# States' buffers in the mixer's row buffer, and context blocks turned through the products' banks

**Profile.** One profiled execution on the slowest core, in us unless ns is written; L12 is line 12 of the kernel. 1 busy time (PEld: TensorE's weight loads), 2 busy tenths in 40 slices (PEclk: granted clock), 3 DMA queues, 4 the chain that ended last, 5 costly groups with the idle time before them and its releaser, 6 DMA issues. The chain is left out here.

```text
span 2397.1 us, 39278 instructions
## 1 busy us (share of the span) xinstructions
PE 2179.7 (91%) x15542; PEld 2013.8 (84%) x15542; DVE 1349.8 (56%) x2096; ACT 992.6 (41%) x1713; POOL 166.2 (7%) x245
## 2 busy tenths in 40 slices
PE   4999999986799999639999999999999999999990
PEld 2878888875688888528999999999999999999980
DVE  2656442407477777464656565655556455655544
ACT  3652221223455554114445444444444444444424
POOL 0000000000111111000000000000000000000000
PEclk8999999998799999758999999999999999999995
DMA  8533443148144443024666666656665665656537
GB/s 283 182 119 133 135 151 100 62 157 254 40 145 146 145 146 124 36 106 155 189 200 179 189 193 191 211 170 184 195 205 175 187 198 184 207 171 191 181 83 298
DMA packets 319483, 395.52 MB, mean 165 GB/s; under 512 B 11534, under 2 KB 273182, under 8 KB 317342
## 3 DMA queue, kind: packets, MB, share of 16 engines
q1 hardware_dynamic: 291150, 295.08, 37.9%
q0 software_dynamic: 19440, 77.60, 11.2%
q10 hardware_dynamic: 8800, 21.56, 2.4%
HBM read 318.12 MB, written 76.09 MB: 164 GB/s over the span
## 5 line engine op out<-in xcount | busy, mean ns | idle before, releaser
L2329 DVE TENSOR_TENSOR experts_wlo<-experts_raw,experts_whi 128x2048 fp32r<-128x2048 f32 x192 | 440.1, 2292 | 399.4 <-ACT experts_whi L2253 399.4
L2187 PE MATMUL experts_ps_r<-experts_xhi,experts_whi 128*128 128x272 f32 x2048 | 602.9, 294 | 5.5 <-DVE experts_xlo L2380 5.5
L2187 PE MATMUL experts_ps_r<-experts_xhi,experts_wlo 128*128 128x272 f32 x2048 | 593.7, 290 | 0.0
L2187 PE MATMUL experts_ps_r<-experts_xlo,experts_whi 128*128 128x272 f32 x2048 | 590.5, 288 | 0.0
L2187 PEld LDWEIGHTS experts_ps_r<-experts_xhi,experts_whi 128*128 128x128 f32 x2048 | 386.6, 189 | 5.9 <-DVE experts_xlo L2380 5.9
L2187 PEld LDWEIGHTS experts_ps_r<-experts_xlo,experts_whi 128*128 128x128 f32 x2048 | 387.3, 189 | 0.0
L2187 PEld LDWEIGHTS experts_ps_r<-experts_xhi,experts_wlo 128*128 128x128 f32 x2048 | 386.2, 189 | 0.0
L2253 ACT ACTIVATE experts_whi<-experts_raw 128x2048 fp32r<-128x2048 f32 x192 | 366.1, 1907 | 13.8 <-DMA experts_raw<-in_w_gate 13.0
L2187 PE MATMUL experts_ps_r<-experts_hhi,experts_whi 128*128 128x272 f32 x1024 | 300.6, 294 | 0.3 <-DVE experts_hlo L2447 0.2
L2187 PE MATMUL experts_ps_r<-experts_hhi,experts_wlo 128*128 128x272 f32 x1024 | 296.2, 289 | 0.0
L2187 PE MATMUL experts_ps_r<-experts_hlo,experts_whi 128*128 128x272 f32 x1024 | 294.7, 288 | 0.0
(11 more groups left out here) (410 smaller groups left out, 3136.0 us busy)
## 6 DMA issues: line engine op xcount, KB each, us to landing
experts_raw<-in_w_gate SPq DMA_DIRECT2D x64, 1024.0 KB, 4.8
experts_raw<-in_w_up SPq DMA_DIRECT2D x64, 1024.0 KB, 4.8
experts_raw<-in_w_down SPq DMA_DIRECT2D x64, 1024.0 KB, 4.8
shared_whalf<-in_w_ada SPq DMA_DIRECT2D x16, 1024.0 KB, 5.2
ssd_mz<-mixed SPq DMA_DIRECT2D x17, 768.0 KB, 7.9
mixed<-front_acc POOLq DMA_DIRECT2D x9, 1024.0 KB, 4.2
resid<-early_xin POOLq DMA_DIRECT2D x17, 512.0 KB, 3.8
ssd_xs<-resid SPq DMA_DIRECT2D x17, 512.0 KB, 4.0
```

The costliest lines, as they stand in the source:

```text
L2187: mm = pe.matmul(dst, w[:, c % RING, kk, cols], r[:, kk, :], start=(kk == 0 and q == 0), stop=(kk == KD - 1 and q == 2))
L2329: dve.tensor_tensor(wlo[:, c % RING, :, :], raw[:, c % RAW, :, :], whi[:, c % RING, :, :].bitcast(F32), ALU.subtract).then_inc(wlo_done, 1)
```

**Timings so far.**

| what | before |
|---|---|
| time, median of 3 runs | 2398.93 us (2395.72 to 2400.6) |
| the profiled execution's own time, and its span | 2398.87 us, 2397.1 us |
| granted PE clock, mean | 0.949 |
| PE busy | 2179.7 us, 91% |
| DVE busy | 1349.8 us, 56% |
| ACT busy | 992.6 us, 41% |
| start of `mixer` (its first PE instruction) | 601.3 us |
| start of `experts` | 1055.8 us |
| first product of expert 0 | 1087.1 us |

**Task.**

```
def step(h, inp):                      # state entering each chunk of 128 tokens
    st, dec = inp
    return h * dec[..., None, None] + st, h
...
y = y + z-gate, norm;  x = x + g_a * (concat([y_pool, y_ssd]) @ w_out)
h = rms_norm(x, norm_ffn_g) * (1 + sc_m) + sh_m
affinity = softmax(h @ w_router);  gate, idx = top_k(affinity.T, cap)   # 256 latent, 16 context rows per expert
xe = h[idx]
hid = silu(xe @ w_gate) * (xe @ w_up);  ye = hid @ w_down * gate         # 16 experts, 1024 wide
x = x + g_m * scatter_add(idx, ye)
```

**Patch.** Three edits. First, `hb` becomes a view of `g.xn`, a buffer that now lives through `back_states` and `mixer` and is the mixer's row buffer `xn`. SP's wait for the stores leaves the end of `back_states`; the mixer's SP waits for them before its first load of `back`, and the mixer's DVE before it first writes `xn`. Second, `context_in` uses the four banks of `ps_r` instead of the two of `ps_x`, and the blocks are turned in the order rows 0 to 3, rows 4 and 5, context 0 and 1, rows 6 and 7, context 2 and 3, context 4 to 7, on all three engines. Third, DVE's `split(0, 0)` stands before `indices(1)` instead of behind it.

```diff
 # back_states
-        hb = k.sb("hb", [P, NB_H, 512])
+        hb = g.xn.rearrange("p b (a c) -> p (b a) c", a=2)
-        hb_stored = k.dma_sems("hb_stored", NB_H)
+        hb_stored = g.hb_stored = k.dma_sems("hb_stored", NB_H)
...
-            for b in range(NB_H):
-                sp.wait_ge(hb_stored[b], 16 * len(range(b, N + 1, NB_H)))
+            g.back_stored = [(hb_stored[b], 16 * len(range(b, N + 1, NB_H))) for b in range(NB_H)]
 # mixer
-        xr, xn = k.sb("xr", [P, 2, D]), k.sb("xn2", [P, 2, D])
+        xr, xn = k.sb("xr", [P, 2, D]), g.xn
...
         def _(sp):
+            for sem, value in g.back_stored:
+                sp.wait_ge(sem, value)
             sp.dma_start(hb[:, 1, :], io["back"][15, :, :]).then_inc(hb_loaded[1], 16)
...
                 if i >= 2:
                     dve.wait_ge(xn_stored[b], 16 * (i // 2))
+                elif i == 0:
+                    for sem, value in g.back_stored:
+                        dve.wait_ge(sem, value)
                 dve.tensor_scalar(xn[:, b, :], xr[:, b, :], ...)
 # experts, PE
             def context_in(kk):
                 if kk == 0:
                     pe.wait_ge(ctx_gathered, 32)
-                if kk < 2:
-                    pe.wait_ge((xf_act, xf_dve)[kk], 4)
-                elif kk % 2 == 0:
-                    pe.wait_ge(ctx_scaled, kk // 2)
-                else:
-                    pe.wait_ge(ctx_chain, C_SCALED + kk // 2)
+                if kk >= 4 and kk % 2 == 0:
+                    pe.wait_ge(ctx_scaled, kk // 2 - 1)
+                elif kk >= 4:
+                    pe.wait_ge(ctx_chain, C_SCALED + kk // 2 - 1)
                 for h in range(2):
-                    ins = pe.transpose(ps_x[:, kk % 2, P * h:P * h + P], ...)
+                    ins = pe.transpose(ps_r[:, kk % 4, P * h:P * h + P], ...)
...
-            for kk in range(KD):
-                rows_in(0, kk)
-            for kk in range(KD):
-                context_in(kk)
+            for kk in range(0, KD + 4, 2):
+                for b in range(2):
+                    if kk < KD:
+                        rows_in(0, kk + b)
+                for b in range(2):
+                    if kk >= 4:
+                        context_in(kk - 4 + b)
 # experts, ACT (even blocks) and DVE (odd blocks): context_in reads ps_r[:, kk % 4], and
-            for kk in range(0, KD, 2):
-                rows_in(0, kk)
-            for kk in range(0, KD, 2):
-                context_in(kk)
+            for kk in range(0, KD + 4, 2):
+                if kk < KD:
+                    rows_in(0, kk)
+                if kk >= 4:
+                    context_in(kk - 4)
 # experts, DVE
             one_hot(1)
+            split(0, 0)
             indices(1)
-            split(0, 0)
```

More of the change, by code:

```diff
@@ L2132, in context_in @@
                     pe.wait_ge(ctx_gathered, 32)
-                if kk < 2:
-                    pe.wait_ge((xf_act, xf_dve)[kk], 4)
-                elif kk % 2 == 0:
-                    pe.wait_ge(ctx_scaled, kk // 2)
-                else:
-                    pe.wait_ge(ctx_chain, C_SCALED + kk // 2)
+                if kk >= 4 and kk % 2 == 0:
+                    pe.wait_ge(ctx_scaled, kk // 2 - 1)
+                elif kk >= 4:
+                    pe.wait_ge(ctx_chain, C_SCALED + kk // 2 - 1)
                 for h in range(2):
-                    ins = pe.transpose(ps_x[:, kk % 2, P * h:P * h + P], yo[:, h, P * kk:P * kk + P], g.ident[:, :])
+                    ins = pe.transpose(ps_r[:, kk % 4, P * h:P * h + P], yo[:, h, P * kk:P * kk + P], g.ident[:, :])
                 ins.then_inc(ctx_turned, 1)
@@ L2261, in context_in @@
                 act.wait_ge(ctx_turned, C_IN + kk + 1)
-                act.activation(kept_c[:, kk, :, :].rearrange("p e c -> p (e c)"), ps_x[:, 0, 0:NE * CAP_C], ACT.Identity,
+                act.activation(kept_c[:, kk, :, :].rearrange("p e c -> p (e c)"), ps_r[:, kk % 4, 0:NE * CAP_C], ACT.Identity,
                                scale=g.scale_m[:, kk, 0:1], bias=g.mod[:, SH_M + kk, 0:1]).then_inc(ctx_scaled, 1)
@@ L2420, in context_in @@
                 dve.wait_ge(ctx_turned, C_IN + kk + 1)
-                step(dve.tensor_scalar(kept_c[:, kk, :, :].rearrange("p e c -> p (e c)"), ps_x[:, 1, 0:NE * CAP_C],
+                step(dve.tensor_scalar(kept_c[:, kk, :, :].rearrange("p e c -> p (e c)"), ps_r[:, kk % 4, 0:NE * CAP_C],
                                        g.scale_m[:, kk, 0:1], g.mod[:, SH_M + kk, 0:1], ALU.mult, ALU.add),
@@ L2474, in _ @@
             one_hot(1)
+            split(0, 0)
             indices(1)
-            split(0, 0)
[L2477 to L2480, removed]
+            for kk in range(1, KD + 4, 2):
+                if kk < KD:
+                    rows_in(0, kk)
+                if kk >= 4:
+                    context_in(kk - 4)
             split(0, 1)
@@ L2597, in build @@
             g.mz_loaded, g.mp_loaded, g.xs_loaded = (kk.sems(n, 2) for n in ("mz_loaded", "mp_loaded", "xs_loaded"))
+            g.xn = kk.sb("xn", [P, 2, D])
             with ExitStack() as turn:
```

**After the run.** The edit hardly moved the run time (-0.31%).

| what | before | after |
|---|---|---|
| time, median | 2399.91 us (2395.72 to 2402.64, 8 runs) | 2393.49 us (2389.45 to 2395.22, 8 runs) |
| ratio, with its 95% interval | | 0.9969 (0.9959 to 0.9978) |
| profiled execution's own time, span | 2398.87 us, 2397.1 us | 2394.85 us, 2393.1 us |
| PE, DVE, ACT busy | 2179.7, 1349.8, 992.6 us | 2180.6, 1349.1, 992.7 us |

The ratio stands for 7.4 us (5.3 to 9.8); the medians differ by 6.42 us. The engines' work is the same to within 1 us; what went is waiting.

The account below looks back on a forecast made before the run. At both edits every engine was taken to wait for one chain, so savings there reach the end: 1.65 us (mixer start) + 4.0 us (experts' entry) = 5.65 us off 2398.93, or 2393.3 us, between 2390.5 and 2397.5.

Parts of the forecast that it names:

- The handover: States' stage end: without the store's landing about 0.45 us remains, so the mixer starts near 599.65, 1.65 us earlier.
- The state that the mixer's SP loads after the moved wait: Mixer's first load of a state: still waits for the stores, but is needed only in the second tile.
- The 4.08 us that DVE waits in front of its last state: States' stage: this wait for a store stays, because the buffers are still three.
- The experts' entry: Experts' stage start: split moved ahead of the indices and six banks instead of two; 4.0 us allowed.
- The last context block: Experts' entry: its end near 1078.2 instead of 1082.29, 4.1 us; row split and first product follow at the same distance.
- The pace of 0.45 us a block with more banks: Experts' entry: with six banks the tail goes at PE's pace, 1.12 us for four turns, about 0.45 us a block.
- the moved weight split: Experts' entry: DVE's 2.29 us split, moved ahead of the indices, falls into DVE's idle time, worth about 2.1 us.
- The way to no gain: Experts' products: clock rising 11 us later loses half a microsecond per microsecond, time 2399 us; chance of within 0.2%: 0.32.

**Why the prediction was right in its sum, and wrong in one split of it.**

The main cause of the 7.4 us (5.3 to 9.8) by the ratio is waiting of PE taken out of two places: the mixer starts 1.69 us sooner after the last state, and the first expert's first product comes 4.38 us sooner after the stage's start, 6.07 us together in the traces. The 1.3 us between the two figures lie inside the interval. Predicted were 1.65 and 4.0 us, or 5.65 us, and a time of 2393.3 us; the median measured is 2393.49 us. That these times agree to 0.2 us is partly luck: the 5.65 us were taken off 2398.93 us, the median of the kernel before over three runs, which over eight is 2399.91 us, and the gain was larger by nearly as much.

The handover. The prediction said that the mixer's start waits for the landing of the last store, and that 0.45 us for the change of blocks would remain after SP's last issue. That store landed 2.0 us after its issue began, before and after alike. In the trace after, that issue ends at 599.71 us and PE starts at 600.15, 0.44 us later. With only this edit made, the time from DVE's last state to the mixer's first PE instruction fell from 2.48 to 0.79 us; with only the other edits made it stayed at 2.49. That it reaches the end is not shown by timing on its own: the ratio of the kernel with only this edit was 0.9995 (0.9986 to 1.0004). That the mixer does not give it back is what the traces show: in both kernels with the edit its PE instructions keep their distance to those of the kernel before to 0.03 us, from 41 to 349 us after its start.

The state that the mixer's SP loads after the moved wait was said to be needed only in the second tile. It was requested at 601.40 us and first used at 638.0, so the moved wait holds up nothing. The 4.08 us that DVE waits in front of its last state were said to stay, and were 4.05 us after.

The experts' entry. The last context block was predicted to end at 1078.2 us, counted in the execution of the kernel before, 22.4 us after the stage's start. It ended at 1079.63 in a stage that began at 1057.55, 22.1 us after, against 26.5 before; the first product followed 4.8 us behind it in both, and the weight load issued just ahead of that product went out 2.46 us before it in both. The pace of 0.45 us a block with more banks was 0.43 us measured (0.85 us for a pair). That this part reaches the end is shown by timing: with only the entry's edits made the kernel took 2395.91 us against 2400.36, a ratio of 0.9975 (0.9964 to 0.9986).

The step that failed is how the entry's gain divides. The prediction gave the moved weight split 2.1 us and so left 1.9 to 2.0 us for the banks. With the split moved alone the entry got 1.47 us shorter, and with the banks and the order changed alone 2.71 us. The 2.1 us are close to the 2.29 us of the split itself, that is to DVE's delay. What PE lost by the late DVE was 1.56 us, its own wait, because in the meantime it had turned one more block for ACT. These two rows of the kernel before show that block and DVE's late one:

```profile
1070.59 0.69 PE L2167 MATMUL experts_ps_x<-kept_ident,experts_xg 128*128 128x128 f32 x2 [0.23 <-ACT experts_xf L2257]
...
1072.25 0.54 DVE L2374 TENSOR_SCALAR experts_xf<-experts_ps_x,kept_scale_m,kept_mod 128x256 f32<-128x256 f32 x1
```

With the split moved alone 1.70 us went between PE's first turn and the first product. Some 0.2 us came back ahead of it: in the three traces with the split moved PE's first turn comes 13.54 to 13.70 us after the stage's start, and in the three without 13.36 to 13.42. The two parts, 1.47 and 2.71, make 4.18 of the 4.38 us, so neither hides the other. The other 0.2 us are, by an estimate from the spacings, mostly the clock's: in the whole change the last four turns start 0.11 us apart instead of 0.21, at a granted clock of 0.90 over that microsecond against 0.50 over the turns before, and with the banks and the order alone all turns of that run stay at 0.21.

The page "Perfetto Trace Analysis" of the Trainium skill, section "Matmuls", says that independent groups should go round different PSUM banks so that taking one out overlaps the next group's matmuls. The trace agrees: with one bank for each reading engine a pair of blocks takes 1.35 us, with four more banks 0.85 us.

The clock. The way to no gain was named as a clock that rises 11 us later than the 5 us behind the first product that it took before. It rose 4.0 us behind it. Over six traces, of the kernels before and after and of four with a part of the change each, that stretch is 3.29 to 5.14 us; the two ends are both from kernels whose entry is unchanged, so it is neither a gain nor a cost of the change. The same scatter makes the two profiled spans differ by only 4.0 us: from the mixer's start to the experts' start the profiled execution after took 457.40 us, the longest of six traces, and the one before 454.50 us, the shortest. The selection holds 1.6 of these 2.9 us: 32 unchanged matmuls took 6.53 us there instead of 5.14, in a window of 8 us with a granted clock of 0.62 instead of 0.81. The other 1.3 us are in the first 41 and the last 39 us of the mixer.

**What to carry to other kernels.**

At a stage's end ask who needs a store's landing: if only a later load does, let that load's queue wait and keep the buffer alive, and the other engines start without it. Price a late engine by the wait of the engine that has to go on, not by its own delay. Where a saving is a few parts in ten thousand, read it from marks inside the stage in several traces, since the span of one trace may scatter by more than the saving.

**What the runs showed of the hardware.**

The rise of the clock from 0.5 (1.2 GHz) to 1.0 (2.4 GHz) came 3.29 to 5.14 us after the first product in six traces with the same stream of products, up to 1.85 us apart, each time after PE had waited some 5.5 us or more for DVE. By the spacing of the products, 0.227 us at the lower level and 0.125 us at the higher, that is an estimated scatter of up to 0.8 us in the end. A window of 8 us that begins some 0.1 us ahead of the first product shows it, here in the whole change (the stretch; busy us and count of PE, PEld, DVE, ACT, POOL; granted clock; DMA share; GB/s):

```profile
1084.35:1092.35 8.00, 7.90 (x48) 7.90 (x49) 2.82 (x3) 2.82 (x3) 0.00 (x0) 0.74 0.74 239
```

The same window in the kernel with the stores' edit alone:

```profile
1086.98:1094.98 8.00, 7.89 (x51) 7.90 (x52) 3.16 (x3) 2.82 (x3) 0.00 (x0) 0.79 0.66 224
```

The mean clock is 0.74 and 0.79, and was 0.67 in the kernel before: in the same 8 us PE got through 48, 51 and 44 matmuls. The page "TensorE: Matmul & The Clock Gate" of the Trainium skill, section "What's actually happening", says that what the gate goes by runs freely and does not start with the kernel, so that one kernel warms up at different points in different runs. The traces agree with the second half, by the 1.85 us between them; no run here shows the first.

DVE's wait for a store in front of its last state was 4.05 to 4.08 us in three traces and 4.89, 5.41 and 5.50 us in the three others. It is larger than the landing that the change took away, and it is still there. The store that it waits for landed 5.5 us after its issue in the kernel before and 6.9 us in the one with the split moved alone, where the median of the stage's 16 stores in the kernel before is 2.6 us. Ahead of it SP had issued the loads of the mixer's first two tiles, and in all six traces it landed 0.66 to 0.70 us after the last of those. So the wait goes with these loads; a run without them, which would show the cause, was not made.

Why the gathered rows release PE some 0.2 us later when DVE's split runs at that time was not tried, and stays open. The second of the two gathers is issued 7.54 or 7.55 us after the stage's start in all six traces, and it is its landing that is later: 13.49 to 13.66 us instead of 13.32 to 13.38.
